# Prompt rows of 16 experts gathered once per layer and summed by one-hot products in an expert-choice mixture (fp32)

### What is the reference?

```python
def expert_choice_moe(h, w_router, w_gate, w_up, w_down):
    B, T, D = h.shape
    cap = CAPACITY_FACTOR * T // N_EXPERTS          # 2*1024/16 = 128, 2*128/16 = 16
    aff = jax.nn.softmax((h @ w_router).astype(jnp.float32), axis=-1)
    gate, idx = lax.top_k(jnp.swapaxes(aff, 1, 2), cap)
    bidx = jnp.arange(B)[:, None, None]
    xin = h[bidx, idx]
    a = jnp.einsum('becd,edf->becf', xin, w_gate)
    u = jnp.einsum('becd,edf->becf', xin, w_up)
    y = jnp.einsum('becf,efd->becd', jax.nn.silu(a) * u, w_down) * gate[..., None].astype(h.dtype)
    return jnp.zeros_like(h).at[bidx, idx].add(y)
# in each layer, for each stream:
        h = modulate(rms_norm(x, g_norm[l, 1]), sh2, sc2)
        x = x + gt2[:, None, :] * expert_choice_moe(h, w_router[l], w_gate_e[l], w_up_e[l], w_down_e[l])
```

### Which lines change?

In routing the prompt's top 16 are picked first. Their rows in the prompt, their rows in the whole residual and their gates go through a small DRAM tensor, so that 128 picks (8 experts of 16) lie on the partitions; two gathers of 128 rows, 16 transposes and 16 modulations then make the columns of all experts, `xTp`, and GpSimd makes a gated one-hot matrix, `spread`, per group. These steps are given to engines while VectorE picks the sample's top 128. In the experts' stage each expert copies its 16 columns from `xTp` and leaves its 16 output columns in `yTp`; after experts 7 and 15 `mix_group` turns the 128 columns to rows, multiplies them by the one-hot matrix (two products of 512 columns) and adds to `acc`, which holds the prompt's residual in SBUF and is stored at the stage's end. The per-expert gather, transposes, weighting and add of the prompt rows are gone. The loop over experts is cut in two.

```diff
+GROUPS = EXPERTS * CAP_P // P
...
-        self.idx_p, self.gate_p = sb("idx_p", [CAP_P, EXPERTS], I32), sb("gate_p", [CAP_P, EXPERTS])
+
+        tail = self.hT[:, 3:8].rearrange("p a t -> p (a t)")
+        self.xTp = tail[:, 0:KT * GROUPS * P].rearrange("p (k n) -> p k n", k=KT)
+        self.yTp = tail[:, KT * GROUPS * P:2 * KT * GROUPS * P].rearrange("p (k n) -> p k n", k=KT)
+        self.spread = tail[:, 2 * KT * GROUPS * P:(2 * KT + 1) * GROUPS * P].rearrange("p (g n) -> p g n", g=GROUPS)
...
+        self.picks = dram("prompt_picks", [3, GROUPS * P])
...
+        sent = sb("sent", [E, 3, CAP_P])
+        came, at_row = sb("came", [P, 3, GROUPS]), sb("at_row", [P, GROUPS], I32)
+        xp = sb("xp", [P, GROUPS, D])
+        TURN = 4 * PIECE
+        shift_at = l * 48 + 3 * KT
...
+                for g in range(GROUPS):
+                    pe.wait_ge(s[f"xp_in{g}"], 16)
+                    for k in range(KT):
+                        mm = pe.transpose(K.ps[:, TURN + g * D + k * P:TURN + g * D + (k + 1) * P], xp[:, g, k * P:(k + 1) * P], K.c("ident"))
+                    mm.then_inc(s["xp_turned"], 1)
                 pe.wait_ge(s["picked"], 1)
                 idn = K.cst[0:E, 0:E]
                 for n, src in enumerate((idxf, val)):
-                    pe.transpose(K.ps[:, n * E:(n + 1) * E], src[:, 0:CAP_S], idn)
-                    mm = pe.transpose(K.ps[0:CAP_P, 64 + n * E:64 + (n + 1) * E], src[:, CAP_S:CAP], idn)
+                    mm = pe.transpose(K.ps[:, n * E:(n + 1) * E], src[:, 0:CAP_S], idn)
                 mm.then_inc(s["columns"], 1)
+
+            @block.sync
+            def _(sp):
+                with nc.allow_non_contiguous_dma("a few words"):
+                    sp.wait_ge(s["p_picked"], 1)
+                    sp.dma_start(K.picks.rearrange("k (e c) -> e k c", e=E), sent[:]).then_inc(s["p_stored"], 16)
+                    sp.wait_ge(s["p_stored"], 16)
+                    sp.dma_start(came[:], K.picks.rearrange("k (g p) -> p k g", p=P)).then_inc(s["p_in"], 16)
+
+            @block.gpsimd
+            def _(pool):
+                pool.wait_ge(s["p_in"], 16)
+                pool.tensor_copy(at_row[:], came[:, 1]).then_inc(s["p_index"], 1)
+                pool.wait_ge(s["p_index"], 1)
+                for g in range(GROUPS):
+                    pool.indirect_dma_start(xp[:, g], None, K.xnorm, bass.IndirectOffsetOnAxis(at_row[:, g:g + 1], 0)).then_inc(s[f"xp_in{g}"], 16)
+                pool.wait_ge(s["logits"], 1)
+                for g in range(GROUPS):
+
+                    pool.tensor_scalar(K.spread[:, g], K.c("iota"), came[:, 0, g:g + 1], came[:, 2, g:g + 1],
+                                       ALU.is_equal, ALU.mult).then_inc(s["spread"], 1)
+                pool.wait_ge(s["spread"], GROUPS)
 
             @block.scalar
             def _(act):
                 act.wait_ge(s["less_max"], 1)
                 act.activation(e[:], e[:], ACT.Exp).then_inc(s["exped"], 1)
+                act.wait_ge(s["logits"], 1)
+                for g in range(GROUPS):
+                    act.wait_ge(s["xp_turned"], g + 1)
+                    for k in range(KT):
+                        a = TURN + g * D + k * P
+                        ins = act.activation(K.xTp[:, k, g * P:(g + 1) * P], K.ps[:, a:a + P], ACT.Identity,
+                                             bias=K.ada[:, 1, shift_at + k:shift_at + k + 1], scale=K.scale[:, l, 1, 1, k:k + 1])
+                    ins.then_inc(s["xp_out"], 1)
...
-                for at, cap, lo, hi in ((0, CAP_S, 0, T_S), (CAP_S, CAP_P, T_S, T)):
+                for at, cap, lo, hi in ((CAP_S, CAP_P, T_S, T), (0, CAP_S, 0, T_S)):
...
+                    if at:
+                        step.did(dve.tensor_copy(sent[:, 0], idx[:, CAP_S:CAP]))
+                        step.did(dve.tensor_scalar(sent[:, 1], idx[:, CAP_S:CAP], float(T_S), None, ALU.add))
+                        step.did(dve.tensor_copy(sent[:, 2], val[:, CAP_S:CAP]))
+                        step.wait()
+                        dve.sem_inc(s["p_picked"], 1)
+                step.did(dve.tensor_copy(idxf[:], idx[:, 0:CAP_S]))
                 step.wait()
                 dve.sem_inc(s["picked"], 1)
...
-                step.did(dve.tensor_copy(K.idx_p[:], K.ps[0:CAP_P, 64:64 + E]))
-                step.did(dve.tensor_copy(K.gate_p[:], K.ps[0:CAP_P, 64 + E:64 + 2 * E]))
...
         def turn_x(pe, e):
             pe.wait_ge(s["xs_in"], e * 16 + 16)
-            pe.wait_ge(s["xp_in"], e * 16 + 16)
             for k in range(KT):
-                a = turned_x(k)
-                pe.transpose(K.ps[:, a:a + CAP_S], xs[:, k * P:(k + 1) * P], K.c("ident"))
-                mm = pe.transpose(K.ps[:, a + CAP_S:a + CAP], xp[:, k * P:(k + 1) * P], K.cst[0:CAP_P, 0:CAP_P])
+                mm = pe.transpose(K.ps[:, TX + k * P:TX + (k + 1) * P], xs[:, k * P:(k + 1) * P], K.c("ident"))
             mm.then_inc(s["x_turned"], 1)
 
         def turn_y(pe, e):
             pe.wait_ge(s["y_act"], e * KT + KT)
+
+            pe.wait_ge(s["ys_out"], e + 1)
             for k in range(KT):
-                pe.transpose(K.ps[:, TR + k * P:TR + (k + 1) * P], yT[:, k, 0:CAP_S], K.c("ident"))
-            for k in range(KT):
-                mm = pe.transpose(K.ps[0:CAP_P, TR + D + k * P:TR + D + (k + 1) * P], yT[:, k, CAP_S:CAP], K.c("ident"))
+                mm = pe.transpose(K.ps[:, TY + k * P:TY + (k + 1) * P], yT[:, k], K.c("ident"))
             mm.then_inc(s["y_turned"], 1)
...
             body(0, False, True)
-            with eng.Fori(1, E - 1) as e:
+            with eng.Fori(1, PER) as e:
+                body(e, True, True)
+            half_way(0)
+            with eng.Fori(PER, E - 1) as e:
                 body(e, True, True)
             body(E - 1, True, False)
 
         with nc.Block() as block:
             @block.sync
             def _(sp):
+                sp.dma_start(acc[:], K.xres[T_S:T, :]).then_inc(s["acc_in"], 16)
...
+                sp.wait_ge(s["acc"], 2 * GROUPS)
+                sp.dma_start(K.xres[T_S:T, :], acc[:]).then_inc(s["acc_out"], 16)
+                sp.wait_ge(s["acc_out"], 16)
...
-                    pool.indirect_dma_start(xp[:], None, K.xnorm, bass.IndirectOffsetOnAxis(ipg[:, 0:1], 0)).then_inc(s["xp_in"], 16)
...
-                    pool.wait_ge(s["yp_out"], e + 1 + 1)
-                    pool.sem_inc(s["order"], 1)
-                    pool.indirect_dma_start(K.xres, bass.IndirectOffsetOnAxis(ips[:, 0:1], 0), yp[:], None,
-                                            compute_op=ALU.add).then_inc(s["yp_added"], 16)
 
                     pool.wait_ge(s["ys_added"], e * 16 + 16)
-                    pool.wait_ge(s["yp_added"], e * 16 + 16)
...
-                        pe.wait_ge(s["ys_out"], e + 1)
-                        pe.wait_ge(s["yp_out"], e + 1)
                         turn_x(pe, e + 1)
...
+                def mix_group(g):
+
+                    pe.wait_ge(s["y_act"], (g + 1) * PER * KT)
+                    pe.wait_ge(s["ys_out"], PER if g == 0 else E + 1)
+                    for k in range(KT):
+                        mm = pe.transpose(K.ps[:, TY + k * P:TY + (k + 1) * P], K.yTp[:, k, g * P:(g + 1) * P], K.c("ident"))
+                    mm.then_inc(s["yp_turned"], 1)
+                    for c in range(2):
+                        pe.wait_ge(s["yp_out"], 2 * g + 2)
+                        mm = pe.matmul(K.ps[:, TY + c * PIECE:TY + (c + 1) * PIECE], K.spread[:, g], yp[:, c * PIECE:(c + 1) * PIECE],
+                                       start=True, stop=True)
+                    mm.then_inc(s["yp_mixed"], 1)
+                    if g == 0:
+                        pe.wait_ge(s["acc"], 2)
                 turn_x(pe, 0)
-                experts(pe, body)
+                experts(pe, body, mix_group)
                 turn_y(pe, E - 1)
+                mix_group(1)
...
-                    for k in range(3, 6):
-                        for r, (lo, hi) in enumerate(((0, CAP_S), (CAP_S, CAP))):
-                            a = turned_x(k)
-                            ins = act.activation(xT[:, k, lo:hi], K.ps[:, a + lo:a + hi], ACT.Identity,
-                                                 bias=K.ada[:, r, shift_at + k:shift_at + k + 1], scale=K.scale[:, l, 1, r, k:k + 1])
+                    for k in range(4, KT):
+                        ins = act.activation(xT[:, k, 0:CAP_S], K.ps[:, TX + k * P:TX + (k + 1) * P], ACT.Identity,
+                                             bias=K.ada[:, 0, shift_at + k:shift_at + k + 1], scale=K.scale[:, l, 1, 0, k:k + 1])
                     ins.then_inc(s["xT"], 1)
...
-                        for r, (lo, hi) in enumerate(((0, CAP_S), (CAP_S, CAP))):
-                            ins = act.activation(yT[:, dt, lo:hi], K.ps[:, DN[dt % 2] + lo:DN[dt % 2] + hi], ACT.Copy,
-                                                 scale=K.ada[:, r, gate2_at + dt:gate2_at + dt + 1])
```

(115 more changed lines are left out.)

### Where does the old version spend its time?

The page is one execution under the profiler, slowest core; times in us unless marked ns, Lnnn a source line. Parts: engine busy times, 40 slices in busy tenths (PEclk is TensorE's granted clock), DMA queues, the critical chain, the costliest instruction groups (busy, mean ns, idle before and its releaser), DMA issues. The chain is left out here.

```text
span 4797.8 us, 60929 instructions
## 1 busy us (share of the span) xinstructions
PE 3961.8 (83%) x23810; PEld 3407.2 (71%) x23810; DVE 1364.4 (28%) x2327; ACT 1091.1 (23%) x2329; POOL 262.8 (5%) x393
## 2 busy tenths in 40 slices
PE   8789977773578399999995999877779579999993
PEld 1279755552444399999985999667664369999993
DVE  0131134444632511111103111177762421111111
ACT  0231123332521011111114111144431011111112
POOL 0000000000000001010100000000000001010100
PEclk9889976666678599999997999988989689999997
DMA  9612110001233077777771221111114147777773
GB/s 323 236 60 82 46 57 16 16 6 42 80 121 118 10 265 262 266 240 264 267 262 58 99 81 64 57 57 54 56 33 167 66 156 259 265 247 266 255 265 102
DMA packets 324232, 677.64 MB, mean 141 GB/s; under 512 B 19233, under 2 KB 42434, under 8 KB 323962
## 3 DMA queue, kind: packets, MB, share of 16 engines
q1 hardware_dynamic: 292396, 569.38, 33.1%
q0 software_dynamic: 29232, 105.82, 8.1%
q10 hardware_dynamic: 2498, 0.96, 0.1%
HBM read 591.83 MB, written 84.80 MB: 141 GB/s over the span
## 5 line engine op out<-in xcount | busy, mean ns | idle before, releaser
L1728 PE MATMUL ps<-moe_xT,weights 128*128 128x144 f32 x8192 | 1017.6, 287 | 5.7 <-ACT moe_xT L1772 5.7
L1728 PEld LDWEIGHTS ps<-moe_xT,weights 128*128 128x128 f32 x8192 | 1011.1, 191 | 6.4 <-ACT moe_xT L1772 5.8
L1755 PE MATMUL ps<-moe_hid,weights 128*128 128x144 f32 x4096 | 536.9, 296 | 1.4 <-DVE moe_hid L1828 1.4
L1755 PEld LDWEIGHTS ps<-moe_hid,weights 128*128 128x128 f32 x4096 | 530.0, 198 | 2.7 <-DVE moe_hid L1828 1.9
L1828 DVE TENSOR_TENSOR moe_hid<-moe_silu,ps 128x144 f32<-128x144 f32 x256 | 78.0, 305 | 1389.0 <-ACT moe_silu L1788 1389.0
L1788 ACT ACTIVATE moe_silu<-ps 128x144 f32<-128x144 f32 x256 | 74.3, 290 | 948.3 <-PE ps L1728 948.3
L1469 PE MATMUL ps<-weights,hT 128*128 128x512 f32 x576 | 265.0, 622 | 20.7 <-DVE out_tmp L1496 16.3
L593 PE MATMUL ps<-in_c_h_hi,in_c_w_hi 128*128 (+1 forms) x768 | 261.7, 341 | 13.4 <-DVE weights_lo L564 11.6
L593 PE MATMUL ps<-in_c_h_hi,weights_lo 128*128 (+1 forms) x768 | 260.1, 339 | 0.0
L593 PE MATMUL ps<-hT_lo,in_c_w_hi 128*128 (+1 forms) x768 | 258.5, 337 | 0.0
L1469 PEld LDWEIGHTS ps<-weights,hT 128*128 128x128 f32 x576 | 113.8, 200 | 163.1 <-issue 140.3
(11 more groups left out here) (391 smaller groups left out, 5465.0 us busy)
## 6 DMA issues: line engine op xcount, KB each, us to landing
weights<-in_w_gate_e SPq DMA_DIRECT2D x64, 2048.0 KB, 7.8
weights<-in_w_up_e SPq DMA_DIRECT2D x64, 2048.0 KB, 14.3
weights<-in_w_down_e SPq DMA_DIRECT2D x64, 2048.0 KB, 7.9
weights<-in_w_ada SPq DMA_DIRECT2D x24, 2048.0 KB, 8.0
weights<-in_w_in_c SPq DMA_DIRECT2D x10, 2048.0 KB, 9.2
feature_rows<-in_c_stage SPq DMA_DIRECT2D x96, 192.0 KB, 1.9
weights<-in_w_in_ab SPq DMA_DIRECT2D x7, 2048.0 KB, 7.7
token_rows<-in_ab_stage SPq DMA_DIRECT2D x36, 256.0 KB, 2.0
```

Source lines behind the costliest of these rows:

```text
L1728: mm = pe.matmul(K.ps[:, a:a + CAP], K.W[:, slot, k, col:col + P], xT[:, k, :], start=(k == 0), stop=(k == KT - 1))
L1755: mm = pe.matmul(K.ps[:, DN[dt % 2]:DN[dt % 2] + CAP], K.W[:, slot, k, col:col + P], hid[:, k, :], start=(k == 0), stop=(k == KT - 1))
```

### How long did it take before?

| | |
|---|---|
| median of three runs | 4802.41 us |
| profiled execution, its span | 4797.8 us |
| TensorE matmul busy | 3961.8 us (83%) |
| VectorE, ScalarE, GpSimd busy | 1364.4, 1091.1, 262.8 us |
| gate and up matmuls (L1728), both layers | 1017.6 us in 8192 instructions, 287 ns each |
| down matmuls (L1755), both layers | 536.9 us in 4096 instructions, 296 ns each |
| 1907 to 2100 us, in the experts' stage of layer 0 | TensorE busy 193.00 of 193.00 us, granted clock 0.98, DMA share 0.77, 261 GB/s |
| 1560 to 1662 us, routing of layer 0 | VectorE busy 66.92 us, TensorE 25.10 us, granted clock 0.50 |

### What happened to the run time?

Faster: a run takes 2.7% less time than it did.

The changed kernel takes 4671.76 us (median of four runs, 4669.22 to 4681.07) against 4802.99 us for the kernel before in the same comparison: ratio 0.973, 95% interval 0.9716 to 0.9744, or 131.2 us less. The profiled execution's span is 4670.9 us, against 4797.8 us.

A forecast was written before the change was run, and what follows sets the result against it. The prediction took TensorE to bound the experts' stage, at a clock of 0.98. Its terms, 109 - 6 - 12 + 4 - 2, made 93 us less, 4709 us; it predicted 4710 us, range 4688 to 4742.

The forecast's parts named there:

- TensorE sets the pace: Experts' stage, 1907 to 2100 us: TensorE busy for all 193.00 us, DMA share 0.77; what leaves TensorE leaves the time.
- 3.4 us per expert: Prompt-row transposes leaving TensorE: 2.53 us before down and 0.87 us after the first tile; 109 us over 32 experts.
- a new wait ahead of down: Down waits for the last hidden tile, with 0.89 us of transposes left as cover: some 0.2 us, 6 us in all.
- a clock of 0.98: TensorE's granted clock in the experts' stage, taken to hold in every stretch at 100% busy that was read.
- feared that it might fall: Rival: with hardly anything but full products, clock falls to 0.91, costing some 115 us, 4825 us; called unlikely, slower 0.03.
- The mix after expert 7: Interrupts TensorE in the experts' stage for eviction, transposes, copy, products and additions: about 6 us, 12 us for two layers.
- The start of a layer: The first gather and modulation of a layer become shorter, saving 2 us each layer, 4 us in the sum.
- The end of the stage: Last prompt add goes, a 512 KB store comes, second mix beside the sample's add: 0 to 3 us better or worse.
- Routing: New routing work lies under 60 us of picking on VectorE and costs under 1 us per layer.

### Why the prediction missed: the transposes also held the clock down

**The main cause was named, and its size nearly right.** The forecast said that TensorE sets the pace in the experts' stage and that the transposes of prompt rows leave it: 3.4 us per expert, less 0.2 us of a new wait ahead of down. Measured were 2.41 us ahead of down and 0.87 us behind the first tile, 3.28 us together. The wait for the last hidden tile, forecast at 0.2 us, is 0.1 us. When unused transposes of the same two kinds were put back into the changed kernel, at the same two places, it took 4807.55 us against 4802.91 us for the kernel before: the whole gain of 131 us hangs on TensorE's transposes, some 105 us by their own time (32 times 3.28) and 27 us by the clock behind them. All else that the change does, the 32 gathers and 32 adds of prompt rows that left DMA and GpSimd, VectorE's shorter work (1364.4 to 1296.1 us) and the mixes, comes to nothing in sum.

**The step that failed was the clock.** The forecast took a clock of 0.98 as a level that holds, and feared that it might fall once TensorE did hardly anything but full products. It was the reverse. The 0.98 was a mean of full clock and of falls to 0.50 (1.2 instead of 2.4 GHz): 16 in all, two of them in the stretch from 1907 to 2100 us from which the forecast took its 0.98. Each came at the end of the alternating transposes of 128 and of 16 rows ahead of down, or up to 0.8 us behind it, and made the 128 down instructions behind it take about 17.6 instead of 15.95 us. TensorE was at 100% busy in the records throughout. With those transposes gone there are none of these falls, the mean clock in the stage is 1.00, and down takes 510.3 instead of 536.9 us: 26.6 us that the sum did not have. In the kernel before, with only the order of these transposes changed (eight of 128 rows, then eight of 16), the stretch was 1.68 instead of 3.42 us long, the falls were gone, down took 510.3 us and the kernel 4721.18 us, with all transfers of prompt rows in place. And in the changed kernel with the transposes put back, the 16 falls and 536.8 us of down were back without one of those transfers. So it is the transposes, not the transfers, that bring the clock down. Whether it takes their alternation or only a stretch of transposes as long as 3.42 us is open: no run has a stretch as long of one shape.

The Trainium skill, "TensorE: Matmul & The Clock Gate", Part 4 (PE-mode transpose), says of a transpose that "it doesn't count as PE-busy the same way". These traces agree in so far as the clock fell behind 3.42 us of transposes at a busy share of 1.00, and in no expert behind stretches of 1.76 us or less.

**Why only half of the experts.** The kernel before has 32 such stretches and 16 falls. With the 3.42 us stretch back in the changed kernel and the time per expert varied by unused transposes elsewhere, the clock fell 2, 8 and 16 times behind it at periods of 51.33, 51.77 and 52.20 us. The stretch is the same each time, so that it probably depends on where in time it lies whether the clock falls behind it; each count is from one profiled execution, and what sets these points of time is not shown. The same page of the Trainium skill, Part 1, says that the window in which TensorE's activity is watched is free-running, that is, it doesn't start with the kernel. That fits these counts, and nothing here shows the window itself.

**Terms off the steady path.** The mix after expert 7 was forecast at 6 us per layer and took 6.3. The start of a layer saved 4.2 us: at half clock the first expert's transposes went from 5.0 to 2.0 us, and the first modulation wait from 2.8 to 1.6 us. The forecast had 2 us for it besides the 2.5 us of transposes that it counted for every expert, so it was near. The end of the stage, forecast as 0 to 3 us either way with 2 us of loss in the sum, saved 3.1 us in layer 0 (18.2 to 15.1 us) and 3.6 in layer 1, of which 0.9 is the last expert's transposes: the second indirect add went, and the store of the prompt's residual lies beside the sample's add. Routing was forecast to grow by under 1 us; from its first product to the first expert's transposes it took 107.7 us against 107.5.

**The sum as it was.** 30 steady turns of 3.28 us (98.4), 26.7 for the clock, 8.4 at the starts and 6.7 at the ends, less 12.6 for two mixes and 0.5 for routing, make 127.1 us; routing and experts of the two layers differ by 126.7 us in the profiles. The forecast had 93. Of the 34 us between, 27 are the clock; most of the rest, 7 us, is the end of the stage (5 us saved besides the transposes, where the forecast had 2 us of loss). The range of 4688 to 4742 us priced the clock to the slow side only.

### What carries over to other kernels?

Compare the mean time of one matmul between groups of the same shape: down at 296 ns beside gate and up at 287 ns showed the clock's loss in the page of before, where a busy share of 100% and a mean clock of 0.98 hid it: the slower group is the one behind the falls. Then find what TensorE did just before the slow ones, with narrow windows; a run of transposes can count as busy in the records and still bring the clock down behind it. If small transposes must be kept, put those of one shape together: here reordering them, with nothing else changed, was worth 82.7 of the 131 us.

### What did the runs show of the hardware that was not expected?

- Transposes of two shapes that alternate are dear. Eight of 128 rows alone take 0.9 us; with eight of 16 rows between them, 3.42 us; one kind after the other, 1.68 us. Why alternating costs twice as much is open.
- The granted clock fell while TensorE's records showed 1.00 busy. What decides is not the busy share of the profile.
- The number of falls was 2, 8 and 16 for the same stretch at three periods of the loop, in one profiled execution each, so 0.87 us of added work per expert, 28 us in all, came with 14 further falls, about 23 us more. Measured, the kernel with both kinds of transposes put back is 53.7 us slower than the one with those ahead of down alone.
- One of the changed kernels, the one with back-to-back transposes put back behind the first tile, also had a fall behind the mix in the middle of a layer, where TensorE was busy for only 3.37 of 6 us. The changed kernel itself had none behind the same mix of layer 0, at 3.23 of 6 us.
